# A two-layer trunk with gathered experts: the tokens in two halves, one half's trunk woven with the other half's experts

**Trace summary.** The page is one execution under the profiler, slowest core; times in us unless marked ns, Lnnn a source line. Parts: engine busy times, 40 slices in busy tenths (PEclk is TensorE's granted clock), DMA queues, the critical chain, the costliest instruction groups (busy, mean ns, idle before and its releaser), DMA issues. The chain is left out here.

```text
span 4023.5 us, 40343 instructions
## 1 busy us (share of the span) xinstructions
PE 3170.5 (79%) x10524; PEld 1743.6 (43%) x10524; DVE 2566.6 (64%) x6022; ACT 1044.5 (26%) x2258; POOL 2011.4 (50%) x2052
## 2 busy tenths in 40 slices
PE   7988775787878787887889787758787877878787
PEld 5648453333334333333355484533343333334333
DVE  1755735677676767677527457356767677776765
ACT  2341222222222222222223413222222222222222
POOL 0000002777777777777600000037777777777775
PEclk9988887888988888888999888878888898889888
DMA  3100122999999999999821001239999999999998
GB/s 128 53 0 1 42 105 91 408 407 408 407 404 409 409 407 409 409 409 407 356 98 46 1 1 42 105 138 408 409 409 409 402 409 409 407 407 409 407 408 330
DMA packets 312005, 1138.90 MB, mean 283 GB/s; under 512 B 33520, under 2 KB 39664, under 8 KB 308720
## 3 DMA queue, kind: packets, MB, share of 16 engines
q0 software_dynamic: 294912, 1073.87, 67.2%
q1 hardware_dynamic: 17008, 63.92, 4.3%
HBM read 1135.56 MB, written 2.10 MB: 283 GB/s over the span
## 5 line engine op out<-in xcount | busy, mean ns | idle before, releaser
L1830 PE MATMUL ps<-arena 128*128 128x512 f32 x4096 | 1948.9, 631 | 594.1 <-ACT arena L1788 594.1
L1747 POOL DMA_INDIRECT arena<-in_peer_u,arena x1024 | 1030.9, 1007 | 1670.2 <-issue 977.7
L1721 DVE SCALAR_TENSOR_TENSOR arena<-arena 128x1024 f32<-128x1024 f32 x1024 | 1253.5, 1226 | 675.8 <-DMA arena<-in_peer_u,arena 630.7
L1830 PEld LDWEIGHTS ps<-arena 128*128 128x128 f32 x4096 | 815.1, 203 | 1614.9 <-issue 1573.9
L1754 POOL DMA_INDIRECT arena<-in_peer_v,arena x1024 | 980.3, 957 | 312.4 <-issue 291.4
L1788 ACT ACTIVATE arena<-arena 128x128 f32<-128x128 f32 x1024 | 391.2, 400 | 1180.6 <-PE ps L1830 1151.0
L420 PE MATMUL ps<-arena 128*128 128x512 f32 x448 | 196.8, 596 | 4.4 <-PEq L223 4.4
L1783 ACT ACTIVATE arena<-arena 128x16 f32<-128x16 f32 x64 | 13.9, 218 | 698.0 <-DVE arena L1721 698.0
L423 PE MATMUL ps<-arena 128*128 128x212 f32 (+3 forms) x768 | 165.5, 371 | 0.0
L423 PEld LDWEIGHTS ps<-arena 128*128 128x128 f32 x768 | 142.9, 190 | 21.7 <-issue 5.1
L1653 PEld LDWEIGHTS ps<-arena 128*128 128x128 f32 x1088 | 135.0, 196 | 34.2 <-issue 34.1
(11 more groups left out here) (367 smaller groups left out, 3048.5 us busy)
## 6 DMA issues: line engine op xcount, KB each, us to landing
arena<-in_w_in SPq DMA_DIRECT2D x18, 1024.0 KB, 4.7
arena<-in_peer_u,arena POOLq DMA_INDIRECT x1024, 6.6
arena<-in_peer_v,arena POOLq DMA_INDIRECT x1024, 6.7
arena<-in_w_out SPq DMA_DIRECT2D x2, 4096.0 KB, 13.4
arena<-in_peer_wq SPq DMA_DIRECT2D x2, 4096.0 KB, 13.6
arena<-in_w_in SPq DMA_DIRECT2D x4, 848.0 KB, 9.7
arena<-in_w_in SPq DMA_DIRECT2D x2, 1120.0 KB, 5.1
arena<-in_w_in SPq DMA_DIRECT2D x2, 1040.0 KB, 5.5
```

What stands on the lines that cost most here:

```text
L1721: nc.vector.scalar_tensor_tensor(ub[g % RING_U], ub[g % RING_U], 1.0, row(h3, c), ALU.mult, ALU.mult, accum_out=dots[:, k:k + 1]).then_inc ...
L1747: pool.indirect_dma_start(ub[g % RING_U], None, K.dram["peer_u"], bass.IndirectOffsetOnAxis(idx[par][:, k:k + 1], 0)).then_inc(K.u_arrived ...
L1830: done = nc.tensor.matmul(K.ps[:, n, :], diag[k % 4], vb[g % RING_V][:, n * 512:(n + 1) * 512], start=False, stop=True, skip_group_check=True)
```

**Starting point.**

| what | value |
|---|---|
| time, median of 3 runs | 4031.66 us (4027.0 to 4036.56) |
| profiled execution, span | 4023.5 us |
| mean granted TensorE clock | 0.881 |
| TensorE busy | 3170.5 us (79%) |
| VectorE busy | 2566.6 us (64%) |
| GpSimd busy | 2011.4 us (50%) |
| ScalarE busy | 1044.5 us (26%) |
| gathers (software queue) | 1073.87 MB, 67.2% of 16 engines' span |
| other loads and stores (hardware queue) | 63.92 MB |

**Reference program.**

```python
def peer_ffn(h, w_query, sub_keys, u_tab, v_tab):
...
        q = (hb @ w_query).reshape(bsz, PEER_BLOCK, PEER_HEADS, 2, half)
        s = jnp.einsum("bthpd,hpnd->bthpn", q, sub_keys).astype(jnp.float32)
        s1, i1 = lax.top_k(s[..., 0, :], PEER_TOPK)
        s2, i2 = lax.top_k(s[..., 1, :], PEER_TOPK)
...
        top, pos = lax.top_k(cand, PEER_TOPK)
        eidx = jnp.take_along_axis(cidx, pos, axis=-1)
        gate = jax.nn.softmax(top, axis=-1)
        act = jax.nn.gelu(jnp.einsum("bthkd,btd->bthk", u_tab[eidx], hb).astype(jnp.float32))
        coef = (gate * act).astype(hb.dtype)
        return jnp.einsum("bthk,bthkd->btd", coef, v_tab[eidx])
...
    for l in range(DEPTH):
        h = rms_norm(x, mix_norm[l])
...
        x = x + jnp.concatenate([y_a, y_b, y_c, y_d], axis=-1).astype(x.dtype) @ w_out[l]
        x = x + memory_xattn(rms_norm(x, xattn_norm[l]), rms_norm(mem, mem_norm[l]), xattn_wq[l],
                             xattn_wk[l], xattn_wv[l], xattn_wo[l], xattn_q_norm[l], xattn_k_norm[l])
        x = x + peer_ffn(rms_norm(x, ffn_norm[l]), peer_w_query[l], peer_sub_keys[l], peer_u[l], peer_v[l])
```

**Change tried.** The 512 tokens become two halves of two tiles. A trunk stage handles one half and leaves the states, the convolution's last columns and the keys to the next half. There are no blocks, no barriers and no loops any more: each engine gets one straight list of instructions, which the Python program writes by taking turns between three sources: the mixer stream, the stream of sparse attention and selection, and the experts. A slice of the experts is one gather of `u`, one of `v`, one dot product, one diagonal and two 128x512 matmuls, issued for different gathers by fixed lags. After each half slice every engine is given trunk work up to a credit, and where a step's input has not been issued yet, that stream waits. The experts of half (layer, h) start when their rows are selected, so the trunk of the next half lies beside them. The first trunk has no experts beside it and the last experts no trunk.

Further parts: the rings are 6 and 8 buffers; weights are streamed for each half through 3 slots; the experts' gelu is made from Square, Exp, Ln and Exp with VectorE's help, in groups of four gathers; x is added when a tile's experts are summed, where before it was loaded into PSUM by a matmul with the identity; the queries of all heads come from 256-column matmuls over the half.

```diff
+HT = 2
+TH = HT * P
...
-SLOT = ND * 320
-NSLOT = 4
+SLOT = ND * 280
+NSLOT = 3
...
+RING_U, RING_V, RING_DIAG = 6, 8, 4
+AHEAD, LAG_DIAG, LAG_V = 5, 6, 8
...
-RING_U, RING_V = 8, 16
...
+PHASES = [(l, half) for l in range(L) for half in range(2)]
...
+class Experts:
+    def __init__(self, K):
...
+    def pool(self):
         K, nc = self.K, self.K.nc
+        u, v, idx = K.region("u", RING_U, D), K.region("v", RING_V, D), K.region("idx", 2, P).bitcast(u32)
+        pool = nc.gpsimd
+        for s in range(-AHEAD, GATHERS + LAG_V + 2):
+            g = s + AHEAD
+            if g < GATHERS:
+                if g % PK == 0:
+                    pool.wait_ge(*self.wait_of(g, "rows"))
+                if g >= RING_U:
+                    pool.wait_ge(K.u_free, g - RING_U + 1)
+                pool.indirect_dma_start(u[:, g % RING_U, :], None, K.dram["peer_u"],
+                                        bass.IndirectOffsetOnAxis(idx[:, (g // TILE) % 2, g % TILE:g % TILE + 1], 0)
+                                        ).then_inc(K.u_arrived[g % RING_U], 16)
+            yield
+            g = s - 1
+            if 0 <= g < GATHERS:
+                if g >= RING_V:
+                    pool.wait_ge(K.v_free, g - RING_V + 1)
+                pool.indirect_dma_start(v[:, g % RING_V, :], None, K.dram["peer_v"],
+                                        bass.IndirectOffsetOnAxis(idx[:, (g // TILE) % 2, g % TILE:g % TILE + 1], 0)
+                                        ).then_inc(K.v_arrived[g % RING_V], 16)
+            yield
...
+    def vector(self):
+        K, nc = self.K, self.K.nc
+        dve = nc.vector
+        u, hb, x = K.region("u", RING_U, D), K.region("h", 2, D), K.region("x", NT, D)
+        gate = K.region("gate", 2, P)
+        dots, sq, xg, z, coef = (K.at(AT["dots"] + 16 * i, 16) for i in range(5))
+        for s in range(-AHEAD, GATHERS + LAG_V + 2):
+            if 0 <= s < GATHERS:
+                if s % TILE == 0:
+                    t = s // TILE
+                    f, c = (t // NT, (t % NT) // 2), t % 2
+                    dve.wait_ge(K.att.act_done, K.att.mark("act", ("h placed", c), f))
+                dve.wait_ge(K.u_arrived[s % RING_U], 16 * (s // RING_U + 1))
+                if s >= 16 and s % 4 == 0:
+                    dve.wait_ge(K.sq_done, s // 4 - 3)
+                nc.vector.scalar_tensor_tensor(u[:, s % RING_U, :], u[:, s % RING_U, :], 1.0, hb[:, (s // TILE) % 2, :], ALU.mult, ALU.mult,
+                                               accum_out=dots[:, s % 16:s % 16 + 1]).then_inc(K.u_free, 1)
+            g = s - LAG_V - 1
+            if g >= 0 and g % TILE == TILE - 1:
+                t = g // TILE
+                dve.wait_ge(K.v_free, g + 1)
+                nc.vector.tensor_tensor(x[:, t % NT, :], x[:, t % NT, :], K.ps[:, 0:2, :].rearrange("p b n -> p (b n)"), ALU.add).then_inc(K.x_done, 1)
+                self.added_n = t + 1
+            yield
+            if s >= 4 and s < GATHERS + 4:
+                G, step = s // 4 - 1, s % 4
+                at = slice(4 * (G % 4), 4 * (G % 4) + 4)
+                g0 = 4 * G
+                if step == 0:
+                    dve.wait_ge(K.u_free, g0 + 4)
+                    if g0 % PK == 0:
+                        dve.wait_ge(*self.wait_of(g0, "gate"))
+                    if G >= 4:
+                        dve.wait_ge(K.coef_done, G - 3)
+                    nc.vector.tensor_tensor(xg[:, at], dots[:, at], gate[:, (g0 // TILE) % 2, g0 % TILE:g0 % TILE + 4], ALU.mult).then_inc(K.xg_done, 1)
+                if step == 1:
+                    dve.wait_ge(K.sq_done, G + 1)
+                    nc.vector.scalar_tensor_tensor(z[:, at], sq[:, at], 1.0 / 0.044715, dots[:, at], ALU.add, ALU.mult).then_inc(K.z_made, 1)
+                    dve.wait_ge(K.z_made, G + 1)
+                    nc.vector.tensor_scalar(z[:, at], z[:, at], LOW / 0.0713548162726, None, ALU.max).then_inc(K.z_done, 1)
+                if step == 2:
+                    dve.wait_ge(K.sig_done, G + 1)
+                    dve.wait_ge(K.xg_done, G + 1)
+                    if G >= 4:
+                        dve.wait_ge(K.diag_done, 4 * (G - 3))
+                    nc.vector.tensor_tensor(coef[:, at], xg[:, at], z[:, at], ALU.mult).then_inc(K.coef_done, 1)
+            yield
+    def scalar(self):
+        K, nc = self.K, self.K.nc
+        act = nc.scalar
+        ident = K.con("ident")
+        dots, sq, xg, z, coef = (K.at(AT["dots"] + 16 * i, 16) for i in range(5))
+        diag = K.region("diag", RING_DIAG, P)
+        one = K.con("one")
+        for s in range(-AHEAD, GATHERS + LAG_V + 2):
+            if s >= 4 and s < GATHERS + 4:
+                G, step = s // 4 - 1, s % 4
+                at = slice(4 * (G % 4), 4 * (G % 4) + 4)
+                if step == 0:
+                    act.wait_ge(K.u_free, 4 * G + 4)
+                    if G >= 4:
+                        act.wait_ge(K.z_made, G - 3)
+                    nc.scalar.activation(sq[:, at], dots[:, at], ACT.Square).then_inc(K.sq_done, 1)
+            yield
+            if s >= 4 and s < GATHERS + 4:
+                if step == 1:
+                    act.wait_ge(K.z_done, G + 1)
+                    nc.scalar.activation(z[:, at], z[:, at], ACT.Exp, scale=-0.0713548162726).then_inc(K.sig_steps, 1)
+                    act.wait_ge(K.sig_steps, 2 * G + 1)
+                    nc.scalar.activation(z[:, at], z[:, at], ACT.Ln, bias=one).then_inc(K.sig_steps, 1)
+                    act.wait_ge(K.sig_steps, 2 * G + 2)
+                    nc.scalar.activation(z[:, at], z[:, at], ACT.Exp, scale=-1.0).then_inc(K.sig_done, 1)
+            g = s - LAG_DIAG
+            if 0 <= g < GATHERS:
+                act.wait_ge(K.coef_done, g // 4 + 1)
+                if g >= RING_DIAG:
+                    act.wait_ge(K.v_free, g - RING_DIAG + 1)
+                nc.scalar.activation(diag[:, g % RING_DIAG, :], ident, ACT.Copy, scale=coef[:, g % 16:g % 16 + 1]).then_inc(K.diag_done, 1)
+            yield
+    def tensor(self):
+        K, nc = self.K, self.K.nc
+        pe = nc.tensor
+        v, diag = K.region("v", RING_V, D), K.region("diag", RING_DIAG, P)
+        for s in range(-AHEAD, GATHERS + LAG_V + 2):
+            g = s - LAG_V
+            go = 0 <= g < GATHERS
+            if go:
+                pe.wait_ge(K.diag_done, g + 1)
+                pe.wait_ge(K.v_arrived[g % RING_V], 16 * (g // RING_V + 1))
+                if g % TILE == 0 and g:
+                    pe.wait_ge(K.x_done, g // TILE)
+                nc.tensor.matmul(K.ps[:, 0, :], diag[:, g % RING_DIAG, :], v[:, g % RING_V, 0:512], start=(g % TILE == 0), stop=(g % TILE == TILE - 1),
+                                 skip_group_check=True)
+            yield
+            if go:
+                nc.tensor.matmul(K.ps[:, 1, :], diag[:, g % RING_DIAG, :], v[:, g % RING_V, 512:D], start=(g % TILE == 0), stop=(g % TILE == TILE - 1),
+                                 skip_group_check=True).then_inc(K.v_free, 1)
+                self.summed_n = g + 1
+            self.at = s + 1
+            yield
+def mix_stages(K):
+    S = K.mix
+    E = K.experts
+    x = K.region("x", NT, D)
+    y, hT = K.region("y", HT, D), K.region("ht", ND, TH)
+    for n, (l, half) in enumerate(PHASES):
+        S.phase = (l, half)
+        tiles = x[:, 2 * half:2 * half + 2, :]
+        narrow = [2, 3, 0, 1] if n == 0 else [2, 3]
+        wide = [2, 3, 4, 5]
+        need = NT * (l - 1) + 2 * half + 2
+        if l and half == 0:
+            x_need = (K.both(K.load_near(("par", l)), E.added(need)), K.x_done, need)
+            yield parameters_in(S, l)
+        elif l:
+            x_need = (E.added(need), K.x_done, need)
+        else:
+            x_need = None
+        yield norm_stage(S, "mix ", tiles, y, K.par("mix_g"), None, hT, wide, x_need, PHASES[n - 1] if n else None)
+        yield projection(S, half, narrow)
+        yield gates(S, narrow)
+        yield convolution(S, half)
+        yield gdn(S, half, narrow)
+        yield ssd(S, half, narrow)
+        yield gla(S, half, narrow)
+        yield out_projection(S, half, wide)
+        if half == 0:
+            yield norm_stage(S, "mem ", K.region("tm", 2, D), y, K.par("mem_g"), None, hT, wide, (K.load_near(("mem", l)), K.mem_in, 16 * (l + 1)), None)
+            yield memory_keys(S)
+        yield norm_stage(S, "xat ", tiles, y, K.par("xattn_g"), None, hT, wide, None, None)
+        yield cross_attention(S, half)
+        yield norm_stage(S, "ffn ", tiles, y, None, K.par("ffn_row"), hT, wide, None, None)
+        yield queries(S, wide)
...
+def att_stages(K):
+    S = K.att
+    for l, half in PHASES:
+        S.phase = (l, half)
+        yield dsa(S, half)
+        yield select(S, l, half)
+class Lane:
+    def __init__(self, gen):
+        self.gen, self.until, self.ended, self.step = gen, None, False, 0
+    def run(self, credit):
+        while credit > 0 and not self.ended:
+            if self.until is not None:
```

(174 more changed lines are left out.)

3123 lines of the change are left out of this document (1639 added, 1484 removed).

**Estimate beforehand.** The prediction took TensorE's work to bound the three inner stages, with the first trunk and last experts exposed: 420 + 3 x 805 + 680 = 3,515 us, in a range of 3,280 to 3,800 us.

**Outcome.** Slower: a run takes 3.1% more time than it did.

| | before | after |
|---|---|---|
| time, median | 4029.98 us (4027.0 to 4036.56, 4 runs) | 4158.67 us (4145.94 to 4167.43, 4 runs) |
| ratio | | 1.031, 95% interval 1.0286 to 1.0334: slower |
| profiled execution, span | 4023.5 us | 4163.2 us |
| TensorE busy | 3170.5 us | 3349.3 us |
| VectorE busy | 2566.6 us | 2657.6 us |

What follows compares the result with a forecast made beforehand.

Steps and rivals of the forecast that it cites:

- The inner stages: Three stages between first trunk and last experts, each a quarter of all work, set by TensorE: 805 us each.
- 793 us of TensorE work: Each inner stage: a quarter of TensorE's 3,170 us, taken to set the stage instead of the gathers.
- waits of one stream that hold up the other: Inner stages: a cost, with static order and smaller rings, taken to cancel against shorter matmuls; 805 us a stage.
- a faster clock: Expert matmuls may get a little shorter: granted clock 0.98 with TensorE busy 96%, 0.87 beside the gathers.
- The gathers would stay at their pace: Inner stages: DMA holds 665 us of gathers and about 75 us of weights; TensorE, not gathers, sets the stage.
- The first half's trunk: Exposed at the start, with its selection: half the work of 628 us but the same dependent chains, 420 us.
- The last experts: Exposed at the end: half of a layer's 1,330 us of experts and a tail, 680 us.
- The rival, 4,260 us: In-order queues let trunk waits stop gathers: four half-layers of about 400 + 665 us; chance of slower 0.05.
- 476: Expert matmuls beside gathers: ns of busy time each, read from 441.5 us for 924 instructions.

**Why the prediction was wrong.**

The prediction was 3,515 us, in a range of 3,280 to 3,800, and faster; measured were 4,159 us against 4,030, slower by 3.1%. The kernel has two layers of 512 tokens, now four half-layers of 256. The prediction added up the first half's trunk (420 us), three inner stages in which a trunk lies wholly beside experts (805 us each, from TensorE's work) and the last half's experts (680 us).

**The main cause.** The kernel rewritten in halves has a longer trunk, by more than the overlap, as it was laid, gave back beyond its costs. With the overlap switched off (no mixers, projections or cross-attention issued beside experts) the changed kernel took 4,628 us, 590 more than the kernel before on the same chip (4,038): in its trace 1,827 us are without gathers for 1,335 before, and the expert stretches are 2,799 us for 2,688. With the overlap on, 563 us of trunk disappeared beneath gathers, which became 100 us longer. By the profiled spans, 492 + 111 - 563 + 100 = 140 us, which is what they differ by. Of the 492 us about half is work and half is waiting: TensorE is busy 1,336 of the 1,827 us and was busy 1,082 of the 1,335. How much of the 590 us comes from the halves as such, and how much from what was changed with them (fewer weight slots, smaller rings, the order of issue, the queries ahead of the gathers), no run shows.

**The inner stages: the step that failed.** That a stage holds 793 us of TensorE work was about right: 800, 833 and 829 us were measured (612 + 187 in the first). That the stage would therefore last 805 us was wrong. The three took 976, 1,007 and 989 us, 171 to 202 us more than forecast. A total of work is a bound only if the work can lie anywhere in the stage, and here it is a chain: all 16 selections of the half before and the norm (288, 308 and 300 us from the first gather to the projection), then the projection (336 us beside the gathers of the first stage, 115 us in the first half, which had the engines to itself), then mixers, output projection, cross-attention and queries, 352 us, of which 91 fitted before the gathers ran out at 1,191 us. So 261 us stood alone, with TensorE busy 187 of them and VectorE 98. That the chain, not the work, set the stage was shown by moving one small stage: with the norm offered to the engines ahead of the selections, which adds and removes no work, the projection began over 160 us sooner, the trunk left alone after the gathers fell from about 263 to about 179 us a stage, and the kernel took 3,948 us, faster than before by 2.2%. The chain can be hastened in its middle too: with the norm left last and only TensorE's credit for trunk work beside experts raised from 0.50 to 0.80, which shortened the first stage's projection from 336 to 237 us, the kernel took 4,021 us, and with both edits 3,895 us. The prediction had named waits of one stream that hold up the other, and had let them cancel against a faster clock; they did not cancel.

**The gathers would stay at their pace.** The sum put the DMA at 740 us a stage, 665 of gathers and 75 of weights, below TensorE's 793, and gave the gathers no price. `u` gathers are 2.58 us apart with nothing beside them (124 in 320 us, in the last half), 2.81 us beside selection (89 in 250 us; VectorE busy 271 of 288 us) and 2.76 us beside the projection (105 in 290 us; TensorE busy 331 of 336 us). The columns of these rows are the busy time of the `u` gathers on GpSimd with their number, clock, DMA share and GB/s:

```profile
500.00:750.00 250.00, 97.87 (x89) 0.88 0.98 370
800.00:1090.00 290.00, 110.74 (x105) 1.00 1.03 410
3770.00:4090.00 320.00, 119.42 (x124) 0.94 1.03 408
```

Beside the projection the full TensorE is not what slows them: the DMA engines move 410 GB/s there, as with gathers alone (408). Of the 118.87 MB in these 290 us, 9.55 MB are the projection's weights, 33 GB/s, and an estimate from that, 2.58 x 408 / (410 - 33) = 2.79 us, is near the 2.76 us measured. Beside selection no weights are moved and the rate itself falls, to 370 GB/s. The overlap cost 100 us in all. It is real and small, under a fifth of the 563 us that it hid. The three overlapped stretches carry 31.6 MB more weights than the same stretches with the overlap off; at 408 GB/s that is, as an estimate, 77 of the 100 us.

**The first half's trunk, 420 us.** It took 476 us. A whole layer's trunk with its first selection took 674.5 us before, so half of it is 337 us; the prediction allowed 83 us over that for the chains of dependent steps, and it was 139. The mixers halved well, 262 us for 512 tokens and 134 to 140 for 256. The stretch from the output projection to cross-attention did not, 112 us for 512 tokens and 98 to 123 for 256. The queries of all heads, once nearly all beside the gathers, now take about 31 us ahead of them in each half. At 256 tokens TensorE waits more: its granted clock was 0.72 in the mixers of a lone half (0.84 before) and 0.72 from the output projection to cross-attention of the first layer's second half, run alone (0.94 before). A granted clock of 0.72 is time spent at 1.2 GHz as well as at 2.4. In the Trainium skill, "TensorE: Matmul & The Clock Gate", section "What's actually happening", an idle TensorE falls to 1.2 GHz and a busy one returns to 2.4 GHz. The trace agrees: 0.72 in the lone mixers, where TensorE was busy 93 of 140 us, and 1.00 beside the projection, where it was busy 331 of 336 us.

**The last experts, 680 us.** They took 715 us: selection still ran beside their first gathers, and the prediction had taken the pace of the old loop, which spreads the selections over the whole stage. With no trunk beside any experts this stretch was 724 us, and 701 us with selection spread more thinly as well. The prediction halved 1,330 us; from the first gather to the last expert matmul a layer's experts took 1,340 us before.

**The rival, 4,260 us.** The prediction's strongest case for the other side was four half-layers of 400 + 665 us with no gain from the overlap. It was nearer the time than the forecast, but by another mechanism. It had each wait of the trunk stop the gathers in the in-order queues. In the three overlapped stretches they did not stop: GpSimd's longest wait between two gathers was 6.4 us. They slowed by 7 to 9% beside the projection and the selections. They stopped because the rows of the next half were not selected: GpSimd idled 1,272 us for a selection's last step, 475 of them before the first gather. The rival's sum without any overlap, 4,260 us, was also too low for what it described: without overlap the kernel took 4,628 us, as a half's trunk is about 450 us (475 the first) and not 400, and its experts about 700 us and not 665.

**Sum.** 56 us more at the start, 557 us more in three stages and 35 us more at the end are 648 us, and 3,515 + 648 = 4,163 us is the profiled span. One reading in the prediction is slightly off, and nothing hangs on it: 924 instructions in 441.5 us are 478 ns each, where it wrote 476.

Not settled: how the 111 us by which the expert stretches are longer even without a trunk beside them divide. Thinner selection brought back 30 us of them, by one run of each kernel; the smaller rings, the gelu in small steps and the four starts were not tried one by one.

**What to carry to other kernels.**

Before an overlap is priced by the busy time of the fullest engine, write down the chain of the part that is hidden: when it may start, how fast it goes at the share of the engines that it gets, and what is left of it when the other part ends. If that rest is not zero, the time is the chain's and not the engine's; here the cheapest gain was to let its first steps go ahead of independent work (211 us). And measure the kernel with the overlap off: rewriting a kernel in halves to get two things to overlap has a price of its own (here 590 us with all that came with it), which the overlap must first earn back.

**What the runs showed of the hardware.**

A full TensorE leaves the DMA engines nearly their whole rate. With TensorE busy 331 of 336 us beside the projection they moved 408 GB/s, and with gathers alone as much; with TensorE busy in the whole of a 200 us stretch, its credit raised and the norm put first, the DMA share was still 0.99 and 379 GB/s were moved. What the gathers lose there goes for the most part to the weights that are loaded beside them (33 to 56 GB/s). And TensorE had the higher granted clock where it had more to do: 1.00 with the projection beside the gathers, 0.94 with the gathers alone (3,770 to 4,090 us).
